# Sums of squares taken along with the residuals, and each stage fetching and splitting the first weights of the next

### What does this kernel compute?

```python
def rmsnorm(x, g):
    return x * rsqrt(mean(x * x, -1) + 1e-6) * g

# first half, 512 tokens: attention, gated convolution, latent attention, attention
for mixer in (diff_attention_0, conv_block, latent_attention, diff_attention_1):
    x = x + mixer(rmsnorm(x, g))        # mixer: x @ w_in, ..., (y * gate) @ w_out

# second half, 768 tokens in the even layer, 512 at its end
for layer in (even, odd):
    x = x + g1 * mixer(rmsnorm(x) * (1 + sc1) + sh1)
    x = x + g2 * swiglu(rmsnorm(x) * (1 + sc2) + sh2)
return rmsnorm(x)
```

### What does the change do?

The squares of X for the norms ahead of four 512-token stages (gated convolution, latent attention, second differential attention, last feed-forward) are made and added in the stage before, tile by tile behind each residual, in bank 7. The two slots for high and low parts now live across the stages. A stage's transfer queue, after its own last weights, fetches the first two chunks of the following stage; the first chunk (in the attentions both, behind blocks 27 and 29 of 32) is also split there. In a norm with ready sums the split of the second chunk stands behind the operand tiles. In the differential attention's output, half of the per-head scaling goes to ScalarE, and the scaling of heads 4 to 7 is done between the first operand tiles. In the latent attention a third of the up-projection's weights and several temporaries move into the slots.

```diff
+    def fetch(self, k, sp, u):
+        self.fetched = True
         for s in range(2):
             if u.splits:
                 sp.wait_ge(k.low[s], u.splits)
-            chunk(s, 0)
+            self.chunk(k, sp, s, 0)
+
+    def load(self, k, sp, u):
+        if not self.fetched:
+            self.fetch(k, sp, u)
...
 def halve_first(k, engine, u, split, phase, s):
+    if s in phase.halved:
+        return
...
+def halve_ahead(k, engine, u, split, phase, s):
+    if split == "take_high":
+        phase.take_high(k, engine, u, 0, s)
+    else:
+        phase.take_low(k, engine, u, 0, s)
+        phase.halved.append(s)
...
     for s in range(2):
         finish(len(work) - 1, work[-1][0].pairs - 1, s)
+        if follow and s == 0:
+            halve_ahead(k, engine, u, split, follow, 0)
...
 class SplitNorm:
     def scalar(self, k, act, u):
-        for y, (kt, r) in enumerate(self.order):
+        for y, (kt, r) in enumerate([] if self.summed else self.order):
...
     def tensor(self, k, pe, u):
+        if self.summed:
+            return
...
     def vector(self, k, dve, u):
-        halve_first(k, dve, u, "take_low", self.phase, 1)
+        if not self.summed:
+            halve_first(k, dve, u, "take_low", self.phase, 1)
         self.feed.vector(k, dve)
+        if self.summed:
+            halve_first(k, dve, u, "take_low", self.phase, 1)
...
+class TailSquares:
+    def scalar(self, act):
+        def square(u, i, s):
+            for t in range(2):
+                b, f = p.bank(s, t), 4 * i + 2 * s + t
+                act.wait_ge(k.drained[b], u.full(b, i))
+                if f >= 4:
+                    act.wait_ge(self.added.sem, self.added.at(f - 3))
+                act.activation(self.ring[f % 4][:, 0:LAT], k.X[:, f * TOK:f * TOK + LAT], ACT.Square)\
+                   .then_inc(self.squared.sem, 1)
...
+    def tensor(self, pe, u):
+        def add(slot):
+            for f in (2 * slot, 2 * slot + 1):
+                if f == 0:
+                    pe.wait_ge(k.drained[7], free)
+                pe.wait_ge(self.squared.sem, self.squared.at(f + 1))
+                mm = pe.matmul(k.ps[7][:, :], k.c("mean"), self.ring[f % 4][:, 0:LAT], start=f == 0, stop=f == KT - 1)
+                mm.then_inc(self.added.sem if f < KT - 1 else k.filled[7], 1)
+        def behind(i, s):
+            if i or s:
+                add(2 * i + s - 1)
+        return behind, lambda: add(3)
...
 class Attention:
+    HALVES_AT = 27, 29
...
+            if x in self.HALVES_AT:
+                halve_ahead(k, dve, u, "take_low", self.follow, self.HALVES_AT.index(x))
...
+            if x in self.HALVES_AT:
+                halve_ahead(k, act, u, "take_high", self.follow, self.HALVES_AT.index(x))
...
 def output_a
+    def scale_vector(dve, h):
+        for place, factor in places(h, (0, 1)):
+            ins = dve.tensor_scalar(place, place, factor, None, ALU.mult)
+        ins.then_inc(scaled.sem, 1)
+
+    def scale_scalar(act, h):
+        for place, factor in places(h, (2, 3)):
+            ins = act.activation(place, place, ACT.Copy, scale=factor)
+        ins.then_inc(scaled_too.sem, 1)
```

More of the change, by code:

```diff
@@ L131, in sb, with hold_slots @@
                                                                    side=side))
+    def hold_slots(self, ctx, side):
+        self.slot_high, self.slot_low = ([self.sb(f"slot_{n}{s}", SLOT, ctx, dt=F32R, side=side) for s in range(2)]
+                                         for n in ("high", "low"))
     def hold_h(self, ctx):
@@ L168, in __init__ @@
         self.weight, self.first, self.pairs, self.kt, self.width = weight, first, pairs, kt, width
+        self.fetched, self.halved = False, []
         self.ranges, self.tokens, self.tiles = ranges, tokens, width // P
@@ L342, in close, with chunk @@
         u.splits += self.pairs
-    def load(self, k, sp, u):
+    def chunk(self, k, sp, s, i):
         n = self.kt * self.width
-        def chunk(s, i):
-            sp.dma_start(k.slot[s][:, 0:n], self.weight[bass.ds(i * 2 + (self.first + s), 1), :, :]
-                         .rearrange("a p n -> (a p) n")).then_inc(k.landed[s], 16)
+        sp.dma_start(k.slot[s][:, 0:n], self.weight[bass.ds(i * 2 + (self.first + s), 1), :, :]
+                     .rearrange("a p n -> (a p) n")).then_inc(k.landed[s], 16)
+    def fetch(self, k, sp, u):
+        self.fetched = True
         for s in range(2):
@@ L448, in halve_first, with drive @@
         phase.take_low(k, engine, u, 0, s)
-def drive(k, engine, u, split, work, begun=False, unrolled=False):
+def halve_ahead(k, engine, u, split, phase, s):
[4 more added lines that the diff above has]
+        phase.halved.append(s)
+def drive(k, engine, u, split, work, begun=False, unrolled=False, follow=None):
     starts = []
@@ L576, in banks, with full @@
     def banks(self):
-        return [7 - r for r in range(len(self.ranges))]
+        return [] if self.summed else [7 - r for r in range(len(self.ranges))]
+    def full(self, u, r):
+        return u.full(7 - r, -1 if self.summed else 0)
     def scalar(self, k, act, u):
         squares, added, root = (k.named(n) for n in ("squares", "square_added", "root_ready"))
-        for y, (kt, r) in enumerate(self.order):
+        for y, (kt, r) in enumerate([] if self.summed else self.order):
             c, n = self.ranges[r]
@@ L632, in counts, with __init__ @@
         n, r = len(self.order), len(self.ranges)
-        return dict(squares=n, square_added=n - r, root_ready=r, rstd_ready=r, **self.feed.counts())
+        return dict(root_ready=r, rstd_ready=r, **self.feed.counts(),
+                    **({} if self.summed else dict(squares=n, square_added=n - r)))
+class TailSquares:
+    def __init__(self, k, ring, phase):
+        self.k, self.ring, self.phase = k, ring, phase
+        self.squared, self.added = k.named("tail_squared"), k.named("tail_added")
+    def scalar(self, act):
+        k, p = self.k, self.phase
+        def square(u, i, s):
[6 more added lines that the diff above has]
+                   .then_inc(self.squared.sem, 1)
+        return square
+    def tensor(self, pe, u):
+        k, free = self.k, u.free(7)
+        def add(slot):
[9 more added lines that the diff above has]
+        return behind, lambda: add(3)
+    def counts(self):
+        return dict(tail_squared=KT, tail_added=KT - 1)
 def load_constants(k, src):
@@ L664 @@
     BLOCKS = 32
+    HALVES_AT = 27, 29
     def __init__(self, k, ctx, maps, keys, scale, stage, score, value, causal, out, neg_lam=None, ssq=None,
[L667 to L669 removed]
+                 order=(2, 1), masks=((), ()), transfers=0, follow=None):
+        self.order, self.masks, self.transfers, self.follow = order, masks, transfers, follow
+        self.staged_by = 16 * transfers
         self.maps, self.keys, self.scale, self.stage, self.score = maps, keys, scale, stage, score
@@ L719, in stage_heads @@
                     engine.wait_ge(k.filled[b], u.full(b, i * 4 + (2 * hh - 3)))
[L720 to L724, removed]
+                for dst, src in self.stage(i, hh):
+                    engine.dma_start(dst, src).then_inc(staged[hh].sem, 16)
         self.close(u)
@@ L895, in counts, with stage_a @@
         return {name: n for name, n in counts.items() if n}
-def stage_a(k, w, j, lambda_init):
+def stage_a(k, w, j, lambda_init, first, follow):
+    out = SplitPairs(w[f"a_out{j}"], 0, 2)
     with ExitStack() as keep:
@@ L906, in stage_a @@
             QK = k.sb("a_qk", 16 * LAT, ctx, side="right")
-            project_a(k, w, j, lambda_init, QK, V, G, neg_lam)
+            project_a(k, w, j, lambda_init, QK, V, G, neg_lam, first)
             O = k.sb("a_out", 4 * D, keep)
@@ L1008, in project_a @@
         op = Operand(k, ctx, LAT)
-        norm = SplitNorm(op, LATENT, lambda r, kt: k.v(f"a_norm{j}", kt), phase=qk)
+        norm = SplitNorm(op, LATENT, lambda r, kt: k.v(f"a_norm{j}", kt), phase=qk, summed=j > 0)
         lam = k.sb("lam", 256, ctx)
@@ L1026, in _ @@
             sp.dma_start(lam[:, :], w[f"lam{j}"]).then_inc(loaded.sem, 16)
-            u[0].add([7], 3)
+            u[0].add(norm.banks())
+            u[0].add([7], 2)
             u[0].add([4, 5], 4)
@@ L1295, in make @@
         k, dve, b, at = self.k, self.dve, 4 + h % 4, slice(h * LAT, (h + 1) * LAT)
+        if self.scale_vector and h + 4 < N_HEAD:
+            self.scale_vector(dve, h + 4)
         dve.wait_ge(k.filled[b], self.u.full(b, h // 4))
@@ L1305, in await_made @@
     def await_made(self, act, h):
+        if self.scale_scalar and h + 4 < N_HEAD:
+            self.scale_scalar(act, h + 4)
         act.wait_ge(self.k.drained[4 + h % 4], self.u.full(4 + h % 4, h // 4))
@@ L1315, in ready, with output_a, places @@
         return lambda kt: pe.wait_ge(low.sem, low.at(kt + 1))
-def output_a(k, w, j, lambda_init, O, ssq, G):
-    steps, root, scaled = k.named("sub_steps"), k.named("sub_root"), k.named("sub_scaled")
```

(129 more changed lines are left out.)

101 lines of the change are left out of this document (51 added, 50 removed).

### Where does the old version spend its time?

One profiled execution on the slowest core, in us unless ns is written; L12 is line 12 of the kernel. 1 busy time (PEld: TensorE's weight loads), 2 busy tenths in 40 slices (PEclk: granted clock), 3 DMA queues, 4 the chain that ended last, 5 costly groups with the idle time before them and its releaser, 6 DMA issues. The chain is left out here.

```text
span 3792.2 us, 41130 instructions
## 1 busy us (share of the span) xinstructions
PE 3305.8 (87%) x16280; PEld 2621.4 (69%) x16280; DVE 1838.3 (48%) x2771; ACT 1211.8 (32%) x2083; POOL 57.7 (2%) x69
## 2 busy tenths in 40 slices
PE   7987897887898779776978989789999988979998
PEld 5866665655687544576867856668888867858886
DVE  4546597443463845773343459542222245443333
ACT  3244323344332612463212212232121233633222
POOL 0000000000000000000000002100000000000000
PEclk9998999999999989898989999889999999989999
DMA  3221211201121212682012122111111111022221
GB/s 142 80 55 56 81 53 45 78 31 52 74 89 62 73 60 88 235 342 78 23 45 89 45 76 78 45 56 67 67 55 67 56 52 39 15 89 89 100 96 60
DMA packets 49234, 291.99 MB, mean 77 GB/s; under 512 B 7495, under 2 KB 7751, under 8 KB 17912
## 3 DMA queue, kind: packets, MB, share of 16 engines
q1 hardware_dynamic: 47032, 283.05, 20.9%
q0 software_dynamic: 2048, 6.82, 0.6%
HBM read 262.84 MB, written 14.68 MB: 73 GB/s over the span
## 5 line engine op out<-in xcount | busy, mean ns | idle before, releaser
L399 PE MATMUL bank<-high,slot_high 128*128 128x512 f32 (+1 forms) x3344 | 1230.0, 368 | 146.8 <-DVE low L328 103.0
L400 PE MATMUL bank<-low,slot_high 128*128 128x512 f32 (+1 forms) x3344 | 1219.1, 365 | 0.0
L401 PE MATMUL bank<-high,slot_low 128*128 128x512 f32 (+1 forms) x3344 | 1211.7, 362 | 0.0
L379 DVE TENSOR_TENSOR slot_low<-slot,slot_high 128x2048 fp32r<-128x2048 f32 (+1 forms) x172 | 389.7, 2266 | 1200.8 <-ACT slot_high L373 1199.8
L399 PEld LDWEIGHTS bank<-high,slot_high 128*128 128x128 f32 x3344 | 635.9, 190 | 272.1 <-issue 145.6
L373 ACT ACTIVATE slot_high<-slot 128x2048 fp32r<-128x2048 f32 (+1 forms) x172 | 325.7, 1893 | 1380.0 <-PE bank L401 1120.2
L401 PEld LDWEIGHTS bank<-high,slot_low 128*128 128x128 f32 x3344 | 633.9, 190 | 102.9
L400 PEld LDWEIGHTS bank<-low,slot_high 128*128 128x128 f32 x3344 | 636.1, 190 | 98.1 <-issue 4.6
L803 DVE TENSOR_REDUCE peak<-bank 128x1 f32<-128x128 f32 (+2 forms) x224 | 109.3, 507 | 176.1 <-PE bank L923 70.0
L853 ACT ACTIVATE prob<-bank,peak_bias 128x128 f32<-128x128 f32 (+2 forms) x224 | 119.6, 539 | 108.9 <-DVE peak_bias L811 108.8
L436 PE MATMUL bank<-slot_high,high 128*128 128x256 f32 x448 | 127.9, 286 | 27.3 <-DVE low L326 27.3
(11 more groups left out here) (366 smaller groups left out, 4053.4 us busy)
## 6 DMA issues: line engine op xcount, KB each, us to landing
mod_raw<-in_mod SPq DMA_DIRECT2D x48, 1024.0 KB, 6.7
slot<-in_gu SPq DMA_DIRECT2D x44, 1024.0 KB, 4.8
slot<-in_a_in SPq DMA_DIRECT2D x32, 1024.0 KB, 4.8
slot<-in_e_rest SPq DMA_DIRECT2D x16, 1024.0 KB, 4.8
slot<-in_down SPq DMA_DIRECT2D x16, 1024.0 KB, 4.7
spectra<-f_spectrum SPq DMA_DIRECT2D x12, 1024.0 KB, 3.8
h_spectrum<-spectra SPq DMA_DIRECT2D x12, 1024.0 KB, 4.9
slot<-in_a_out SPq DMA_DIRECT2D x8, 1024.0 KB, 5.3
```

The costliest lines, as they stand in the source:

```text
L379: dve.tensor_tensor(k.slot_low[s][:, 0:n], k.slot[s][:, 0:n], k.slot_high[s][:, 0:n].bitcast(F32), ALU.subtract).then_inc(k.low[s], 1)
L399: pe.matmul(out, wh, xh, start=kt == 0, stop=False)
L400: pe.matmul(out, wh, xl, start=False, stop=False)
L401: mm = pe.matmul(out, wl, xh, start=False, stop=kt == self.kt - 1)
```

### How long did it take before?

| | us |
|---|---|
| median of 3 runs | 3795.97 |
| lowest and highest | 3789.47, 3796.83 |
| the profiled execution, its own time | 3793.96 |
| span of the profiled execution | 3792.2 |
| TensorE (PE) busy | 3305.8 (87%) |
| VectorE (DVE) busy | 1838.3 (48%) |
| ScalarE (ACT) busy | 1211.8 (32%) |
| split products (L399, L400, L401), busy | 1230.0, 1219.1, 1211.7 |
| low parts of weights (L379), busy | 389.7 in 172 instructions |
| high parts of weights (L373), busy | 325.7 in 172 instructions |
| squares added up (L602), busy | 71.6 in 176 instructions |

### What did the forecast say?

The prediction took TensorE to bound the kernel (87% busy), idle at seams between stages. Gains of 20, 22, 9 and 3 us sum to 54, less 6: 3796 - 48 = 3748 us, range 3727 to 3772 us.

### What happened to the run time?

The edit hardly moved the run time (-0.29%).

The changed kernel took 3785.98 us (median of 6 runs, 3778.2 to 3790.24), the kernel before, measured beside it, 3794.92 us (6 runs, 3789.47 to 3798.44). The ratio is 0.9971, with a 95% interval from 0.9961 to 0.9981: 0.3% faster, about 9 to 11 us. The forecast was 48 us. The profiled execution took 3787.38 us, with a span of 3785.6 us and a granted clock of 0.947.

The account below looks back on a forecast made before the run.

Parts of the forecast that it names:

- the splits of the output weights: Attention loops: weight splits placed there cost 3.5 us each time, as VectorE of the differential ones is almost without gaps.
- Four norms with sums made ahead: Norms before gated convolution, latent, second attention, last feed-forward: squares summed during the residuals win net 5 us each, 20 us.
- The outputs of the attentions start sooner: Outputs of four attentions: shorter waits for the first tile, less 3.5 us per loop, net 22 us.
- The short convolution's first product: Start of the short convolution: of the 10.3 us wait for split weights, 9 us go.
- Remaining seams: The other seams between stages: perhaps 3 us won.
- the 6 us that the forecast took off: Whole kernel: 6 us deducted from the summed gain, since a shortened wait often shows a second one behind it.
- The rival on record: Attention splits and additions stall in-order engines, 10 us in eight places, and the clock falls: 3805 us; slower, chance 0.03.

### Why the prediction missed

The prediction put the gain at 48 us, and 9 to 11 us came. The main cause is a term that the prediction did not have: the change moved the buffers for the split weights (the slots), and TensorE's products slowed by 3% in the 512-token stages, from 226.8 to between 233 and 234 ns from one start to the next. Summed over the trace that cost 28.7 us. Moving the same buffers by some hundred words, so that their distance to the operand tiles was a multiple of 2048 bytes again, brought the kernel from 0.9971 to 0.9906 of the time before, about 25 us, with the same instructions; a gap of 320 bytes put into the kernel before slowed that one by 0.52% (0.35 to 0.69%). The prediction does not mention the moved buffers, and so puts them at nothing. Nothing in the page of before prices it, but it could be listed as a risk: TensorE bounds the stages at 226.8 ns a product, and every product takes its weights from one of the moved buffers.

The Trainium skill, "TensorE: Matmul & The Clock Gate", section "Step-by-step: what each phase is for", says that TensorE has two independent read ports, so that loading the next weights takes no bandwidth from the running product. The measurement here differs, and it decides: a change in nothing but the distance between the two streams' buffers turns 226.8 into 233 ns, so here they are not free of each other. How they meet inside the chip, no run here shows.

The second miss is a mis-sized term: what the splits of the output weights cost inside the attention loops. The prediction said 3.5 us in each attention. Measured are 13.2 and 14.0 us in the differential ones, 4.4 and 3.5 us in the other two, 35 us in all. Its reason was that VectorE is almost without gaps there; it priced VectorE's work, 2.29 us for each of two splits, at less than their sum, and no wait for the other engine. But the split is a relay of two engines, each with its own queue in order. The last one in the first differential attention, timeline after:

```profile
328.94 1.92 ACT L381 ACTIVATE slot_high<-slot 128x2048 fp32r<-128x2048 f32 x1
330.90 2.29 DVE L387 TENSOR_TENSOR slot_low<-slot,slot_high 128x2048 fp32r<-128x2048 f32 x1 [3.74 <-ACT slot_high L381]
...
333.82 0.62 DVE L900 SCALAR_TENSOR_TENSOR mix<-prob,inv_total,mix 128x384 f32<-128x384 f32 x1
...
334.50 0.90 PE L839 MATMUL bank<-con,mix 128*128 128x128 f32 x3 [7.83 <-DVE mix L900]
```

VectorE reached its half early and stood 3.74 us until ScalarE, which had exponentials and an output to finish first, had done its half. Then came its own 2.29 us, and only then the `mix` that TensorE waited 7.83 us for. The price is the wait plus the work, twice in each loop: 3.57 + 2.29 and 3.74 + 2.29 us, 11.9 of the 13.2 us. Without the splits in the loops, and with the weights still fetched ahead, the loops were as long as before. The outputs behind them then begin later, so only a part of the 35 us comes back: with the buffers at a good distance the kernel without these splits took 3746.73 us against 3760.34 us with them, 13.6 us less (7 us by the starts of the products).

The other steps of the prediction, by the starts of the same products in both traces:

- Four norms with sums made ahead, 5 us each, 20 us: right in mechanism and nearly in size. The gaps shrank by 8.7, 8.2, 6.0 and 8.3 us; the additions inside the stages cost 3.5 us each and 3.7 us once, measured with aligned buffers. Net 17 us instead of 20.
- The outputs of the attentions start sooner: forecast 7.5 us in the differential ones and 11.1 and 10.3 us in the others, measured 7.9, 7.7, 10.2 and 11.4 us. Right. But with 35 us lost in the loops the net was 2 us, not 22.
- The short convolution's first product, 9 us: 10.4 us. Its start moved by 8.8 us. The rest is clock: before, TensorE had stood idle for 10.35 us and its first 3.4 us of products ran at a granted clock of 0.50 (0.63 us for 512 columns); now, behind an idle time of 1.56 us, the same products run at 1.00 (0.40 us).
- Remaining seams, 3 us: 6.6 us.

With the added term: 17 + 2 + 10 + 7 - 29 = 7 us, and the spans differ by 6.6 us. The forecast time of 3748 us was thus not reached by the change as it stands. The kernel freed of both losses is 1.33% (1.16 to 1.50%) faster than before, and its profiled span is 47.1 us shorter. That this is nearly the 48 us of the forecast is luck: in that kernel the loops have no splits, the outputs bring 12 us and not 22, the norms 17 and not 20, the short convolution 10 and not 9, the remaining seams 8 and not 3, and nothing is lost of the 6 us that the forecast took off.

The rival on record had two halves. That splits and additions would stall the in-order engines by more than their own length, 10 us in each of eight places, came in part: 13.2 and 14.0 us in two attention loops, 4.4 and 3.5 us in the other two, while the additions cost no more than their own 3.6 us. That the saved idle time would cost granted clock did not come: 0.945 before, 0.947 after.

### What carries over to other kernels?

When a change moves buffers that a bounding engine reads, price the place as well as the order: take the start-to-start time of back-to-back products before and after, and if it moved while the granted clock did not, look at the distances in the memory plan; here a multiple of 256 bytes between streamed tiles and weights kept 226.8 ns. Work that two in-order engines hand to each other costs, inside a full loop, the wait for the hand-over and not only its own duration, so put it where both queues are idle. And put two traces of the same work side by side product by product: a step in the difference is a wait, a slope is a pace.

### What did the hardware show that was not expected?

- A product of 512 columns (fp32r operands, weights of 128 x 128 loaded beside it) takes 226.8 ns from start to start when the distance from the streamed tile's buffer to the weights' is a multiple of 256 bytes, and 232.4, 233.3 and 233.4 ns with 128, 64 and 32 bytes more, at a granted clock of 1.00. Where in the memory the buffers lie did not matter: slots at the far end ran at 226.8 ns once the distance was right, and no start address of the slots was good or bad by itself.
- The fast pace is rigid, nearly all starts being 226 or 227 ns apart; the slow one is a repeating beat, of 231 to 238 ns in the changed kernel's last feed-forward and of 228 to 241 ns with the gap of 128 bytes.
- In the 768-token stages, where products of 512 and 256 columns alternate, aligned distances are not the best: 512-column products of the first feed-forward took 234, 235 and 227 ns in turn aligned, and 228, 231 and 232 ns in the changed kernel. The changed kernel without the splits in the attention loops, with the same memory plan, had 234 ns for all three. This is left open.
